# Attention products with V in one run per pair of pairs, and one negated maximum per head

## The chip, the cores and the metric

The kernel runs on one core of a Trainium2 chip. The metric is the device time of one execution in microseconds (us), taken as the median of several runs. Engines are named as in the profile: PE (TensorE, matrix products; PEld is its weight load), DVE (VectorE), ACT (ScalarE), POOL (GpSimd) and SP (SyncE, which issues the DMAs here).

## What is computed

Two transformer blocks in a row on 512 latent tokens and 256 context tokens of width 1024, all in float32. The first block has a layer with full attention (eight latent-attention heads of query width 96, eight grouped-query heads of width 64) and a feed-forward net, then an mLSTM layer and another feed-forward net. The second block has two layers with window attention, a Fourier mix and a short convolution. The change touches only the three attention stages. Cut to what matters there:

```python
def attend(q, k, v):                      # first block: all keys (256 context + 512 latent)
    def block(qi):                        # 128 queries at a time
        s = jnp.einsum('bqgrd,bsgd->bgrqs', qi, k).astype(jnp.float32) * scale
        p = jax.nn.softmax(s, axis=-1).astype(v.dtype)
        return jnp.einsum('bgrqs,bsgd->bqgrd', p, v)
    ...
def sink_softmax(s, sink_b):
    m = jnp.maximum(jnp.max(s, axis=-1, keepdims=True), sink_b)
    e = jnp.exp(s - m)
    return e / (jnp.sum(e, axis=-1, keepdims=True) + jnp.exp(sink_b - m))
def window_attention(q, k, v, kc, vc, sink_b):   # second block: context keys and a band of the latent keys
    ...
        s_loc = jnp.where(valid, s_loc, -jnp.inf)
        p = sink_softmax(jnp.concatenate([s_ctx, s_loc], axis=-1), sink_b).astype(v.dtype)
        return p[..., :nc] @ vc + p[..., nc:] @ vs          # written as einsums
```

A context query sees the 256 context keys only; in the full attention a latent query sees all 768 keys.

## The kernel before

Every engine has its own instruction stream, written out by hand in the order in which it is to run; semaphores join the streams. `step("name", ...)` in the code is the semaphore value that a named step of another engine reaches, and `mark("name", ...)` is the step that raises it. An engine runs its stream strictly in order, so an instruction that waits holds up all that stands behind it on that engine.

An attention stage works through a list of **pairs** (`attn_pairs`, L483). A pair is two heads (s = 0 and 1) for one tile of 128 queries; two pairs in succession make a **block** b (pairs 2b and 2b+1). There are three stages:

- "even", from about 310 to 533 us: 24 pairs of latent attention (per head pair six query tiles: two context tiles with 256 keys, four latent tiles with 768), then 24 pairs of grouped-query attention (8 pairs with 256 keys, then 16 with 768). In the second half the two heads lie in the two halves of the rows of PE (`split`), and their score products run side by side.
- "win0", from about 2165 to 2272 us: 24 pairs of window attention. Besides the keys, one column for the sink. Eight pairs have 256 keys (2 key tiles of 128), eight have 4 key tiles and eight have 5. All are `split`.
- "win1", from about 2521 to 2604 us: 16 pairs, eight with 4 key tiles and eight with 5.

For pair u the steps are: PE makes the scores of both heads into the two PSUM tensors `pairs[0]` and `pairs[1]`, each of two banks of 512 columns (L1221); DVE takes the negated row maximum of each head (`negmax`, L2129); ACT takes the exponentials with the row sum (`exps`, L1669); DVE scales by the reciprocal sum (`scale`, L2155); PE turns the probabilities tile by tile (`turn`, L1270), in four groups per pair (two heads, two halves of the key tiles) through three PSUM banks; ACT evicts three of the groups and DVE the fourth into the buffers `PTE` or `PTW`; PE multiplies with V (`pv`, L1283), both pairs of a block at a time, in two halves of the key tiles, into one PSUM bank `side[0]`; and ACT and DVE carry the result out (`out`).

The order of the streams round this: PE runs, for each u, the scores of u+1, the turn of u, and from u = 2 one half of the product with V of block u // 2 - 1 (L1299 to L1306); ACT runs the eviction of the first group of u, the two exponentials of u+1, then the other two evictions of u (L1703); DVE runs the two maxima of u+1, its eviction of u, and the two scalings of u+1 (L2183). The score tensors have one copy only: the scores of u+1 wait for the exponentials of u (`free_scores`, L1239; with `split` both heads are waited for ahead of the first product, else each head for its own). Block b's products wait for the evictions of its pairs and for the result of block b-1 to be carried out.

`negmax` before the change, for more than 512 columns, takes two maxima, one per bank, and joins them; the first begins when the first bank's scores are there, for which PE raises a mark of its own (`first_bank`, L1235).

Of the kernel before, what the change touches and what calls it, by code (L numbers as in the profile page):

```python
# [18 lines left out]
ALU = mybir.AluOpType  # L19
AF = mybir.ActivationFunctionType  # L20
AX = mybir.AxisListType.X
# [319 lines left out]
def build_program(nc, dram, step):  # L341
# [9 lines left out]
    def sb(name, shape, off, dt=F32):  # L351
        return nc.alloc_sbuf_tensor_at(name, shape, dt, offset=base + int(off * kb))
# [20 lines left out]
    STAT = sb("STAT", [P, 64], rest + 0.0625)  # L373
# [66 lines left out]
    pairs = [ctx.enter_context(nc.psum_tensor(f"pair{i}", [P, D], F32)) for i in range(3)]  # L440
# [89 lines left out]
    def attn_half(x, half):  # L530

        first = x["nt"] - x["nt"] // 2
        return (0, first) if half == 0 else (first, x["nt"])
# [10 lines left out]
    def attn_out():  # L544

        return side[0][:, 0:2 * P]
# [453 lines left out]
    def _(eng):  # L1000
        pe = Engine(eng, "pe_done", step)
# [120 lines left out]
        for p in phases:  # L1122
            if p[0] == "cvec":
                pe.wait_ge(consts_loaded, 16 * 4)
            elif p[0] == "jobs":
# [6 lines left out]
                for stage, j in staged(js):  # L1132
# [54 lines left out]
                    if stage == 2:  # L1187
                        if (j.kind == "qk") or j.kind == "krope":
                            take("side0")
                            pe.wait_ge(*step("scaled", j.n))  # L1190
                            b = KR[0:96, :] if j.kind == "krope" else ring_of[j.more["dst"]][0:j.m, j.more["at"], :]
# [18 lines left out]
            elif p[0] == "attn":  # L1210
                w = p[1]
# [9 lines left out]
                def scores(p):  # L1221
                    x = prs[p]
                    pieces = []
                    for c0, n, k in x["k"]:
                        for a, b in ((c0, min(512, c0 + n)), (max(512, c0), c0 + n)):
                            if a < b:
                                whole = b - a == n
                                pieces.append((a, b, k if whole else [t[:, a - c0:b - c0] for t in k]))
                    last = [None, None]

                    def piece(s, a, b, k, masked):
                        pos = (64 * s, 0) if x["split"] else (0, 0)
                        last[s] = mm(pairs[s][:, a:b], x["q"][s], k[s], start=not masked, stop=True, tile_position=pos)  # L1233

                    def first_bank(s, b):  # L1235
                        if b == 512:
                            last[s].then_inc(*pe.mark("s", w, p, s, 0))

                    def free_scores(s):  # L1239
                        if p:  # L1240
                            pe.wait_ge(*step("exp", w, p - 1, s))

                    if x["split"]:
                        free_scores(0)
                        free_scores(1)
                        for s in range(2):
                            if x["mask"] is not None:
                                mm(pairs[s][:, 0:pieces[0][1]], BAND[:, 0, :], x["mask"], start=True, stop=False)
                            if x["sink"] is not None:
                                mm(pairs[s][:, x["L"]:x["L"] + 2], BAND[:, 3, :], x["sink"][s], start=True, stop=True)  # L1250
                        for n, (a, b, k) in enumerate(pieces):
                            for s in range(2):
                                piece(s, a, b, k, n == 0 and x["mask"] is not None)
                                if x["wide"] > 512:
                                    first_bank(s, b)
                                    if x["L"] == 512:
                                        pe.also("s", w, p, s)
                        for s in range(2):
                            if b > 512 or x["wide"] <= 512:
                                last[s].then_inc(*pe.mark("s", w, p, s))  # L1260
                    else:
                        for s in range(2):
                            free_scores(s)
                            for a, b, k in pieces:
                                piece(s, a, b, k, False)
                                if x["wide"] > 512:
                                    first_bank(s, b)
                            last[s].then_inc(*pe.mark("s", w, p, s))

                def turn(p):  # L1270
                    x = prs[p]
                    for s in range(2):
                        pe.wait_ge(*step("scaled", w, p, s))
                        for half in range(2):
                            c = 4 * p + 2 * s + half
                            if c >= 3:
                                pe.wait_ge(*step("pte", w, c - 3))
                            a, b = attn_half(x, half)
                            for i in range(a, b):
                                ins = nc.tensor.transpose(attn_turned(c)[:, (i - a) * P:(i - a) * P + P], T[2 * (p % 2) + s][:, i * P:i * P + P], IDENT)  # L1280
                            ins.then_inc(*pe.mark("pt", w, c))

                def pv(b, half):  # L1283
                    x = prs[2 * b]
                    out = attn_out()
                    if half == 0 and b >= 1:
                        pe.wait_ge(*step("oread", w, b - 1))
                    for c in range(8 * b + 6 + half, 8 * b - 1, -2):
                        pe.wait_ge(*step("pte", w, c))
                    for i in range(*attn_half(x, half)):  # L1290
                        for s in range(2):
                            pt = (PTE if w == "even" else PTW)[b % 2][:, i, 2 * s:2 * s + 2, :]
                            ins = mm(out[64 * s:64 * s + 64, :], x["v"][s][i], pt, start=i == 0, stop=i == x["nt"] - 1, tile_position=(0, 64 * s))  # L1293
                    if half:
                        ins.then_inc(*pe.mark("pv", w, b))

                n = len(prs)
                scores(0)
                for u in range(n):  # L1299
                    if u + 1 < n:  # L1300
                        scores(u + 1)
                    turn(u)
                    if u >= 2:
                        pv(u // 2 - 1, u % 2)
                for half in range(2):
                    pv(n // 2 - 1, half)  # L1306
                free[0], free[1] = ([("exp", w, n - 1, s)] for s in range(2))
# [451 lines left out]
    def _(eng):  # L1759
        dve = Engine(eng, "dve_done", step)  # L1760
        V = nc.vector
        TT, STT, TS = V.tensor_tensor, V.scalar_tensor_tensor, V.tensor_scalar
# [254 lines left out]
        for pi, p in enumerate(phases):  # L2017
# [16 lines left out]
            elif p[0] == "jobs":  # L2034
                js = p[1]
                for stage, j in staged(js):
                    if stage == 0 and j.kind not in ("mod", "modsum"):
# [6 lines left out]
                        if summed(j) or j.kind == "tokmaj":  # L2044

                            side_jobs = [x for x in js[:i] if x.alt == j.alt and (summed(x) or x.kind == "tokmaj")]
                            last = side_jobs[-1] if side_jobs else None
# [3 lines left out]
                            last = side_jobs[-1] if side_jobs else None  # L2051
# [68 lines left out]
            elif p[0] == "attn":  # L2120
                w = p[1]
# [7 lines left out]
                def negmax(p, s):  # L2129
                    x = prs[p]  # L2130
                    st = 12 * (p % 4)
                    m, nm = [STAT[:, st + 4 * h + s:st + 4 * h + s + 1] for h in range(2)], STAT[:, st + 2 + s:st + 3 + s]
                    if x["wide"] > 512:
                        dve.wait_ge(*step("s", w, p, s, 0))
                        V.tensor_reduce(m[0], pairs[s][:, 0:512], AX, ALU.max).then_inc(*dve.mark())  # L2135
                        dve.wait_ge(*step("s", w, p, s))
                        V.tensor_reduce(m[1], pairs[s][:, 512:x["wide"]], AX, ALU.max).then_inc(*dve.mark())
                        dve.wait_ge(*dve.own())
                        TS(nm, m[0], m[1], -1.0, ALU.max, ALU.mult).then_inc(*dve.mark("nmax", w, p, s))  # L2139
                    else:  # L2140
                        dve.wait_ge(*step("s", w, p, s))
                        V.tensor_reduce(m[0], pairs[s][:, 0:x["wide"]], AX, ALU.max).then_inc(*dve.mark())
                        dve.wait_ge(*dve.own())
                        TS(nm, m[0], -1.0, None, ALU.mult).then_inc(*dve.mark("nmax", w, p, s))  # L2144

                def evict(p, s):
                    x = prs[p]
# [29 lines left out]

                n = len(prs)
                negmax(0, 0)
                negmax(0, 1)  # L2180
                scale(0, 0)
                scale(0, 1)
                for u in range(n):  # L2183
                    if u >= 4 and u % 2 == 0:
                        out(u // 2 - 2)
                    if u + 1 < n:
                        negmax(u + 1, 0)
                        negmax(u + 1, 1)
                    evict(u, 0)
                    if u + 1 < n:  # L2190
                        scale(u + 1, 0)
                        scale(u + 1, 1)
# [9 lines left out]
            elif p[0] == "fourier":  # L2202
# [4 lines left out]
                for f in range(2):  # L2207
                    pr = uses[0] % 2
                    uses[0] += 1
                    for s, at, size in ((0, 0, LAT), (1, LAT, CTX))[0:2 - l]:  # L2210
                        h, c = size // 2, pairs[pr][:, at:at + size // 2 + 1]
# [253 lines left out]
```

## Time and profile before

| | |
|---|---|
| time, median of 3 runs | 2685.76 us (2684.03 to 2691.88) |
| profiled execution, its own time | 2681.82 us |
| span of the profiled execution | 2679.9 us, 34047 instructions |
| busy over the span | PE 92%, PEld 73%, DVE 59%, ACT 35%, POOL 7% |
| chain that ended last, by engine | PE 79%, DVE 12%, ACT 4%, DMA 3% |
| mean granted TensorE clock | 0.965 of full speed |

The profile is of one execution. A row of the timeline gives the start, the duration, the engine, the source line and the operation; "x12" means that twelve instructions were merged into one row, and a bracket tells how long the engine was idle before and what ended the wait. A float32 product of PE counts as two instructions. In the chain of waits a piece lasts until the next piece on the chain begins, so its durations are start to start; in the other views a duration runs to the instruction's own end, which overlaps the next.

### The profile page before, as it was taken

Reading aid. Unit: us, or ns where it says so; the run is one execution under the profiler, and the core shown is the slowest. Engines: PE = TensorE matmul, PEld = TensorE weight load, DVE = VectorE, ACT = ScalarE, POOL = GpSimd, SP = SyncE. Lnnn points to the kernel's source line nnn. Section 1 sums busy time; section 2 is a strip of 40 time slices with the busy share of each in tenths; the row PEclk is TensorE's granted clock in tenths of the full one; section 3 lists DMA queues with packets and bytes.
Section 4 is the critical chain, followed back from the end, with each engine's and each line's share of the span. In section 5 each row is a group of like instructions: output and inputs, shape, how many; then the busy total and the mean of one; then the engine's idle time right before and its main releaser. Section 6 shows DMA issues by size and latency. Waiting matters only on the chain.

```text
span 2679.9 us, 34047 instructions
## 1 busy us (share of the span) xinstructions
PE 2476.7 (92%) x13796; PEld 1966.6 (73%) x13796; DVE 1577.8 (59%) x2723; ACT 930.9 (35%) x1659; POOL 190.3 (7%) x149
## 2 busy tenths in 40 slices
PE   4999898998999999989998889999989989989887
PEld 2875564587888888868886767877768856858765
DVE  4255578837756575665426578877752256363564
ACT  3334455624212121234233332322342145343352
POOL 0000001002101011100000011111100000000010
PEclk8999899998999999999999899999989989999999
DMA  6233200022332332312120144454312110112301
GB/s 228 84 113 110 83 1 1 1 89 77 100 125 97 112 111 87 110 56 63 57 86 1 48 149 155 153 171 150 119 56 61 63 68 1 48 39 87 106 1 63
DMA packets 65998, 223.13 MB, mean 83 GB/s; under 512 B 7216, under 2 KB 10928, under 8 KB 65072
## 3 DMA queue, kind: packets, MB, share of 16 engines
q1 hardware_dynamic: 63648, 214.13, 23.8%
q10 hardware_dynamic: 2192, 6.82, 0.7%
q8 instruction: 109, 1.79, 0.3%
q14 instruction: 49, 0.40, 0.1%
HBM read 218.82 MB, written 2.10 MB: 82 GB/s over the span
## 4 chain that ended last, share of the span: by engine, by line
PE 79%; DVE 12%; ACT 4%; DMA 3%; issue 1%; POOL 1%; SPq 0%; DVEq 0%; ACTq 0%
PE pair L1063 21%; PE pair L1064 20%; PE pair L1065 20%; PE pair L1233 4%; DMA RAW<-in_w 2%; DVE T L1928 2%; PE side L1293 2%; DVE STAT L2135 2%; ACT T L1675 2%; PE pair L1280 1%; DVE ACC L1917 1%; PE pair L1089 1%; PE side L1194 1%; DVE WL L1777 1%; DVE STAT L2139 1%
## 5 line engine op out<-in xcount | busy, mean ns | idle before, releaser
L1063 PE MATMUL pair<-HH,WH 128*128 128x512 f32 (+2 forms) x2496 | 888.4, 356 | 46.2 <-DVE HL L1936 36.3
L1064 PE MATMUL pair<-HL,WH 128*128 128x512 f32 (+2 forms) x2496 | 872.0, 349 | 0.0
L1065 PE MATMUL pair<-HH,WL 128*128 128x512 f32 (+2 forms) x2496 | 871.3, 349 | 0.0
L1777 DVE TENSOR_TENSOR WL<-RAW,WH 128x1024 fp32r<-128x1024 f32 (+4 forms) x286 | 313.2, 1095 | 537.8 <-ACT WH L1392 528.6
L1392 ACT CAST WH<-RAW 128x1024 fp32r<-128x1024 f32 (+4 forms) x286 | 270.5, 946 | 903.6 <-DMA RAW<-in_w 901.7
L1063 PEld LDWEIGHTS pair<-HH,WH 128*128 128x128 f32 (+1 forms) x2496 | 477.1, 191 | 134.2 <-DVE HL L1936 48.9
L1064 PEld LDWEIGHTS pair<-HL,WH 128*128 128x128 f32 (+1 forms) x2496 | 478.7, 192 | 59.7 <-issue 2.6
L1065 PEld LDWEIGHTS pair<-HH,WL 128*128 128x128 f32 (+1 forms) x2496 | 478.0, 192 | 59.7
L1917 DVE SCALAR_TENSOR_TENSOR ACC<-MODW,CVF,ACC 128x512 f32<-128x512 f32 x336 | 305.6, 967 | 0.0
L1063 PE MATMUL pair<-DH,WH 128*128 128x512 f32 (+3 forms) x624 | 227.2, 364 | 11.7 <-POOL DL L2292 10.4
L1064 PE MATMUL pair<-DL,WH 128*128 128x512 f32 (+3 forms) x624 | 220.6, 354 | 0.0
L1065 PE MATMUL pair<-DH,WL 128*128 128x512 f32 (+3 forms) x624 | 220.4, 353 | 0.0
L1063 PEld LDWEIGHTS pair<-DH,WH 128*128 128x128 f32 (+1 forms) x624 | 117.6, 188 | 38.7 <-POOL DL L2292 13.8
L1675 ACT ACTIVATE T<-pair,STAT 128x768 f32<-128x768 f32 (+4 forms) x176 | 127.5, 727 | 27.8 <-DVE STAT L2144 13.2
L1064 PEld LDWEIGHTS pair<-DL,WH 128*128 128x128 f32 (+1 forms) x624 | 117.7, 189 | 16.8
L1065 PEld LDWEIGHTS pair<-DH,WL 128*128 128x128 f32 (+1 forms) x624 | 117.4, 188 | 17.1
L2135 DVE TENSOR_REDUCE STAT<-pair 128x1 f32<-128x512 f32 x128 | 87.8, 686 | 45.4 <-PE pair L1233 45.2
L1845 DVE SCALAR_TENSOR_TENSOR X<-pair,MOD,X 128x512 f32<-128x512 f32 x120 | 75.5, 657 | 55.8 <-PE pair L1065 55.7
L2290 POOL CAST DH<-T 128x768 fp32r<-128x768 f32 (+1 forms) x44 | 44.1, 1002 | 759.6 <-DVE T L1839 533.7
L1280 PE MATMUL pair<-CONST,T 128*128 128x128 f32 x506 | 93.5, 294 | 4.8 <-DVE T L2162 2.3
L2162 DVE TENSOR_SCALAR T<-T,STAT 128x256 f32<-128x256 f32 (+3 forms) x176 | 93.9, 533 | 6.2
L1810 DVE SCALAR_TENSOR_TENSOR T<-pair,PAR,T 128x255 f32<-128x255 f32 (+1 forms) x78 | 51.5, 661 | 77.7 <-ACT T L1458 59.3
(317 smaller groups left out, 2652.6 us busy)
## 6 DMA issues: line engine op xcount, KB each, us to landing
RAW<-in_w SPq DMA_DIRECT2D x249, 512.0 KB, 3.5
MODW<-in_w SPq DMA_DIRECT2D x96, 512.0 KB, 4.3
RAW<-in_w SPq DMA_DIRECT2D x49, 384.0 KB, 3.0
RAW<-in_w SPq DMA_DIRECT2D x16, 256.0 KB, 2.6
DFL<-in_dft_lat ACTq DMA_DIRECT2D x4, 1024.0 KB, 7.5
X<-in_x SPq DMA_DIRECT2D x1, 3072.0 KB, 16.1
out_x<-X SPq DMA_DIRECT2D x8, 256.0 KB, 2.0
RAW<-in_w SPq DMA_DIRECT2D x12, 128.0 KB, 2.0
```

Of the source, the lines that this page charges most:

```text
L1063: mm(out[0:j.m, c:e], wh[k], a, start=k == 0, stop=False)
L1064: mm(out[0:j.m, c:e], wh[k], b, start=False, stop=False)
L1065: ins = mm(out[0:j.m, c:e], wl[k], a, start=False, stop=k == j.k - 1)
L1233: last[s] = mm(pairs[s][:, a:b], x["q"][s], k[s], start=not masked, stop=True, tile_position=pos)
L1280: ins = nc.tensor.transpose(attn_turned(c)[:, (i - a) * P:(i - a) * P + P], T[2 * (p % 2) + s][:, i * P:i * P + P], IDENT)
L1392: nc.scalar.copy(WH[:, j.n % NRING, 0:c], RAW[:, j.n % NRING, 0:c]).then_inc(*act.mark("hi", j.n))
L1675: A(T[2 * (p % 2) + s][:, 0:x["wide"]], pairs[s][:, 0:x["wide"]], AF.Exp, bias=STAT[:, st + 2 + s:st + 3 + s], accum_out=STAT[:, st + 6 + ...
L1777: TT(WL[:, j.n % NRING, 0:c], RAW[:, j.n % NRING, 0:c], WH[:, j.n % NRING, 0:c].bitcast(F32), ALU.subtract).then_inc(*dve.mark("lo", j.n))
L1845: STT(x, pairs[pr][:, a:b], modv(m["blk"], m["gate"] + m["col"], s), x, ALU.mult, ALU.add).then_inc(*dve.mark("xcol", j.n, s))
L1917: STT(acc, w, c, acc, ALU.mult, ALU.add).then_inc(*dve.mark("msum", j.b, k, v))
L2135: V.tensor_reduce(m[0], pairs[s][:, 0:512], AX, ALU.max).then_inc(*dve.mark())
L2162: TS(t, t, STAT[:, st + 10 + s:st + 11 + s], None, ALU.mult).then_inc(*dve.mark("scaled", w, p, s))
```

## The change

On PE, the products with V of a block are no longer issued half by half behind the turns of the two pairs that follow it: for even u nothing is issued, and for odd u both halves, in one run behind the turn of the second pair. The marks for the first bank of scores are gone; one mark per head is raised by its last score product. On DVE, `negmax` is one reduction over all columns of a head, with the sign turned in the same instruction, in place of two reductions and a joining operation (or, for up to 512 columns, a reduction and a multiplication by -1).

```diff
@@ scores (PE)
-                    def first_bank(s, b):
-                        if b == 512:
-                            last[s].then_inc(*pe.mark("s", w, p, s, 0))
...
                         for n, (a, b, k) in enumerate(pieces):
                             for s in range(2):
                                 piece(s, a, b, k, n == 0 and x["mask"] is not None)
-                                if x["wide"] > 512:
-                                    first_bank(s, b)
-                                    if x["L"] == 512:
-                                        pe.also("s", w, p, s)
                         for s in range(2):
-                            if b > 512 or x["wide"] <= 512:
-                                last[s].then_inc(*pe.mark("s", w, p, s))
+                            last[s].then_inc(*pe.mark("s", w, p, s))
                     else:
                         for s in range(2):
                             free_scores(s)
                             for a, b, k in pieces:
                                 piece(s, a, b, k, False)
-                                if x["wide"] > 512:
-                                    first_bank(s, b)
                             last[s].then_inc(*pe.mark("s", w, p, s))
@@ the loop over pairs (PE)
                     turn(u)
-                    if u >= 2:
-                        pv(u // 2 - 1, u % 2)
+                    if u >= 2 and u % 2:
+                        for half in range(2):
+                            pv(u // 2 - 1, half)
@@ negmax (DVE)
-                    m, nm = [STAT[:, st + 4 * h + s:st + 4 * h + s + 1] for h in range(2)], STAT[:, st + 2 + s:st + 3 + s]
-                    if x["wide"] > 512:
-                        dve.wait_ge(*step("s", w, p, s, 0))
-                        V.tensor_reduce(m[0], pairs[s][:, 0:512], AX, ALU.max).then_inc(*dve.mark())
-                        dve.wait_ge(*step("s", w, p, s))
-                        V.tensor_reduce(m[1], pairs[s][:, 512:x["wide"]], AX, ALU.max).then_inc(*dve.mark())
-                        dve.wait_ge(*dve.own())
-                        TS(nm, m[0], m[1], -1.0, ALU.max, ALU.mult).then_inc(*dve.mark("nmax", w, p, s))
-                    else:
-                        dve.wait_ge(*step("s", w, p, s))
-                        V.tensor_reduce(m[0], pairs[s][:, 0:x["wide"]], AX, ALU.max).then_inc(*dve.mark())
-                        dve.wait_ge(*dve.own())
-                        TS(nm, m[0], -1.0, None, ALU.mult).then_inc(*dve.mark("nmax", w, p, s))
+                    nm = STAT[:, st + 2 + s:st + 3 + s]
+                    dve.wait_ge(*step("s", w, p, s))
+                    V.tensor_reduce(nm, pairs[s][:, 0:x["wide"]], AX, ALU.max, negate=True).then_inc(*dve.mark("nmax", w, p, s))
```

## Rows read from the trace of the kernel before

**Rows 1.** Granted clock and busy time by windows (engine busy us, clock, DMA), grouped-query stage.

```profile
445.00:534.00 89.00, 82.27 (x545) 48.96 (x543) 74.17 (x197) 56.58 (x133) 0.00 (x0) 0.96 0.00 1
```

**Rows 2.** Timeline, grouped-query stage: start us, us, engine, line, operation, tiles, count, [idle <-releaser].

```profile
468.30 1.56 PE L1233 MATMUL pair<-GK,GQ 64*128 64x512 f32 x8 [0.25 <-ACT T L1675]
...
469.79 0.55 PE L1280 MATMUL side<-CONST,T 128*128 128x128 f32 x3
...
471.40 1.52 PE L1293 MATMUL side<-PTE,VG 128*64 128x256 f32 x12
...
471.91 0.90 ACT L1675 ACTIVATE T<-pair,STAT 128x768 f32<-128x768 f32 x1 [0.16 <-DVE STAT L2139]
...
473.05 1.56 PE L1233 MATMUL pair<-GK,GQ 64*128 64x512 f32 x8
```

**Rows 3.** One line's instructions: ns min/median/max, first and last start, shapes.

```profile
L2135 DVE TENSOR_REDUCE STAT<-pair x128: 679/683/693, 318.3 to 2597.5; 128x1 f32<-128x512 f32 x128
...
L2142 DVE TENSOR_REDUCE STAT<-pair x48: 408/418/426, 311.8 to 2189.6; 128x1 f32<-128x256 f32 x32, 128x1 f32<-128x257 f32 x16
...
L2144 DVE TENSOR_SCALAR STAT<-STAT x48: 153/153/155, 312.2 to 2190.0; 128x1 f32<-128x1 f32 x48
```

**Rows 4.** Chain of waits, ends of two attention stages: start us, us, what.

```profile
530.12 2.81 PE side L1293 x24
...
2270.33 1.95 PE side L1293 x16
```

**Rows 5.** Timeline of the window stage, query tile with five key tiles.

```profile
2229.44 0.36 PE L1248 MATMUL pair<-BAND 128*128 128x256 f32 x1
...
2231.25 0.77 PE L1280 MATMUL pair<-CONST,T 128*128 128x128 f32 x5
...
2232.30 0.80 ACT L1675 ACTIVATE T<-pair,STAT 128x641 f32<-128x641 f32 x1
...
2232.74 1.08 PE L1293 MATMUL side<-PTW,SV 128*64 128x256 f32 x8
...
2233.35 0.80 ACT L1675 ACTIVATE T<-pair,STAT 128x641 f32<-128x641 f32 x1 [0.16 <-DVE STAT L2139]
...
2234.38 0.36 PE L1248 MATMUL pair<-BAND 128*128 128x256 f32 x1 [0.55 <-ACT T L1675]
```

**Rows 6.** Timeline of the window stage, query tile with four key tiles, PE.

```profile
2205.15 0.30 PE L1248 MATMUL pair<-BAND 128*128 128x128 f32 x1 [1.04 <-ACT T L1675]
...
2206.74 0.44 PE L1280 MATMUL pair<-CONST,T 128*128 128x128 f32 x2
...
2208.02 1.08 PE L1293 MATMUL side<-PTW,SV 128*64 128x256 f32 x8
...
2209.71 0.35 PE L1248 MATMUL pair<-BAND 128*128 128x256 f32 x1 [0.61 <-ACT T L1675]
```

**Rows 7.** Timeline of the latent-attention stage, tiles with 768 keys.

```profile
350.80 2.85 PE L1233 MATMUL pair<-MK,MQ 96*128 96x512 f32 x8
...
354.40 0.90 ACT L1675 ACTIVATE T<-pair,STAT 128x768 f32<-128x768 f32 x1
...
355.62 1.12 PE L1233 MATMUL pair<-MK,MQ 96*128 96x512 f32 x2
```

**Rows 8.** Chain of waits in the latent-attention stage.

```profile
360.50 2.78 PE pair L1233 x8
...
370.15 1.06 PE pair L1233 x4
```

**Rows 9.** Timeline, PE in the window stages: first instruction after a gap.

```profile
2195.50 0.30 PE L1248 MATMUL pair<-BAND 128*128 128x128 f32 x1 [1.37 <-ACT T L1675]
...
2536.50 0.30 PE L1248 MATMUL pair<-BAND 128*128 128x128 f32 x1 [1.63 <-ACT T L1675]
```

**Rows 10.** Busy time by windows, around the second gap; clock is third from the end.

```profile
2537.00:2538.00 1.00, 1.00 (x14) 0.95 (x12) 0.07 (x1) 0.00 (x0) 0.00 (x0) 0.90 0.08 16
...
2541.00:2542.00 1.00, 1.00 (x9) 0.51 (x5) 0.80 (x3) 0.67 (x4) 0.00 (x0) 0.89 0.00 0
```

## The prediction

> **What bounds the kernel now.** The change lies in the three attention stages alone, some 415 of 2680 us, so I read the windows over these stages first, then the chain of waits inside them, then the timeline of one period of each kind of pair. In the grouped-query stage PE is busy 82 of 89 us at 0.96 of full clock [rows 1]: it is close to being the bound, but not quite. One iteration there is the distance between two starts of the scores, 468.30 to 473.05, 4.75 us [rows 2]. PE needs 1.49 for the scores, 1.61 for the turns and about 1.5 for half a block's product with V, 4.6 in all; what ends the iteration is the loop scores, two maxima, second exponential, and the next scores begin 1.14 after that exponential starts [rows 2]. The five-key tiles of the window stages are alike: 4.94 per iteration, the scores released by ACT after 0.55 of idling [rows 5]. The four-key tiles take 4.56, with idle gaps on PE of 0.61 to 1.04 [rows 6]. In the latent-attention stage PE works through: the next scores start 4.82 after the last, with a product with V up to that moment [rows 7], and the chain there is PE pieces only [rows 8]. So in every wide stage **two limits lie side by side**: PE's total work, and the loop over DVE and ACT, which PE cannot run ahead of, since there is one copy of the scores.
>
> **The maxima.** A maximum over 512 columns takes 0.683 us, over 256 it takes 0.418 [rows 3], so 1.035 ns a column. No row shows a reduction across two banks or with the sign turned. From the slope 768 columns cost 0.95, 641 columns 0.82, 513 columns 0.68. From below it cannot cost less than the larger of its two parts (0.68); from above it is their sum, 1.10 for 768. I take the slope, as the columns are what the two rows differ in. The joining operation goes (0.15 for one like it [rows 3]), but DVE now starts when both banks are written, not the first. Behind DVE's later wait stand its eviction and its scalings, which wait for ACT anyway; ACT's exponential is the one that feels it, and it is in the sums below.
>
> **The products with V.** No instruction goes, and no DMA is moved. A whole block of 24 instructions takes 2.81 in one run, one of 16 takes 1.95 [rows 4]: 0.1075 each, 2.38 for 20, and one start-up of about 0.1 saved per block. What moves is where they lie. In an even iteration PE now has scores and turns only, and the loop over DVE and ACT ends last; in an odd one PE has scores, turns and the whole block, and PE ends last. What used to hide the loop's slack is gone in one iteration and overflows in the next. The waits inside the products (evictions, the result of the block before) are older than before and cost nothing; a block's result is complete in the same place as before, so ACT, DVE and the buffers' reuse see no delay.
>
> Grouped-query, 768 keys. Even: scores in at 1.5, two maxima of 0.95 to 3.4, then 1.14 [rows 2]: 4.55, against 4.75. Odd: 1.49 + 1.61 + 2.81 + 0.1 for the switch to the next scores = 6.0. Together 10.55, where two iterations now take 9.5 to 9.6: **+0.9 to 1.0 per block**. Six blocks lie wholly inside: +5.5. The last block's product before the stage ends has nothing beside it and is longer by 1.4; the even iterations at both ends gain 0.2 to 0.3 each. Sum +6.1.
>
> Window, five key tiles. Even: scores in at 1.9 (1.81 to the turns [rows 5], and the last piece's end); the first exponential stays at 2.86, since an eviction stands before it on ACT; the second follows at 3.66 (DVE would allow 3.55) and the scores 1.03 behind it [rows 5]: 4.69. Odd: 1.81 + 1.49 + 2.38 + 0.1 = 5.8. Together 10.5 against 9.87: **+0.6**. Of eight such blocks in the two stages, those with shorter neighbours work out at 0.2 to 0.8; sum +4.4.
>
> Window, four key tiles. Even: scores in at 1.7 (1.59 to the turns [rows 6]), two maxima of 0.68 to 3.07, an exponential and restart of about 0.92 (an estimate: 1.03 less the shorter exponential): 4.0 against 4.56. Odd: 1.59 + 1.28 [rows 6] + 1.95 + 0.1 = 4.9. Together 8.9 against 9.12, so a small gain, and more (0.55 an iteration) at the stage starts, where no or only a short product follows. With +0.9 for the last product of each stage: -1.5 in all.
>
> Latent attention, 768 keys. Here ACT's exponential stands behind the eviction of the first turned group, which PE makes after both heads' scores; it starts 3.60 after the scores [rows 7] whatever DVE does, so the loop is 4.75 (between 4.5 and the 4.82 seen). Per head pair three blocks: a context block's product in the odd iteration, four instructions more than now, 4.82 + 4 x 0.1075 = 5.25, with 4.75 before it: +0.35 over 9.64. The next block, with context scores in its odd iteration, now takes 9.65 [rows 8]; then the even part is 4.75 plus 0.35, as the second head's scores wait for the second exponential, and the odd part 1.06 [rows 8] + 1.46 for the turns (4.82 less 2.78 [rows 8] and 0.58 for a four-instruction product) + 2.81: 10.4, +0.75. The third, +0.1. Four head pairs: +4.8.
>
> Pairs with 256 keys: the multiplication by -1 goes (0.153 [rows 3]), partly behind an eviction on ACT: -1.2 over sixteen pairs.
>
> **Sum without the clock:** 6.1 + 4.4 - 1.5 + 4.8 - 1.2 = +12.6.
>
> **The clock.** In the new even iterations PE idles in one piece: 4.55 less 3.1, some 1.4 us in the grouped-query stage and with five key tiles, where it idles about 0.6 now. In this trace a gap of 1.37 and one of 1.63, each behind a stretch without a product with V or with only a short one, were followed by a fall from 2.4 to 1.2 GHz [rows 9]; the second spell lasted some 3.4 us (0.90 of full clock in the us in which it began, 0.89 in the one in which it ended [rows 10]). A gap of 1.04 was not [rows 6], transposes and product behind it having their usual lengths. The new gaps lie at the lower of the two falls. A spell in an odd iteration, which PE bounds, costs half its length less what falls into waits: 1.4 to 1.7. There are 14 blocks with such a gap. I count five spells, +7, as gaps of this size stand at the edge; none and fourteen are the bounds.
>
> The Trainium skill, "TensorE: Matmul & The Clock Gate", section "A second HAM failure mode: psum-queue depth-cycling", tells that short idling of PE between groups of matmuls can make its clock swing between the two levels; it speaks against this change, and by it every such gap would fall. The trace agrees for gaps of 1.37 and 1.63 and not for 1.04.
>
> **Forecast.** The profiled execution took 2681.82 us, 4 us under the median of the runs and 2 under their lowest. 2681.8 + 12.6 + 7 = 2701.4 against that execution; against the median, 2685.8 + 19.6 = **2705**. Its own range, by the ends above, is 2695 to 2713.
>
> **Rivals.** (1) The clock falls in nearly every gap: fourteen spells of 1.5 give +21, 2685.8 + 12.6 + 21 = 2719. For it: both gaps over 1.3 us fell. Against: both came after thinner stretches than these. (2) A wash: PE's ends are modelled, so the odd iterations may be 0.4 shorter than I sum, and the even ones end earlier by as much as the maxima gain; 30 wide blocks at 0.4 take 12 of the 20 back, 2693 or less. (3) Faster: PE is not what ends the odd iterations, because its true work per block is 1.4 us below the rows, and the loop over DVE and ACT bounds every iteration. Then only its gain counts: 0.2 for 16 grouped-query pairs, 0.25 for 16 five-key and 0.55 for 16 four-key pairs, -16, 2670. It decides where scores, turns and a whole block come below about 4.6; the chain of PE pieces in the latent stage [rows 8] speaks against. (4) The one-pass maximum isn't cheaper: at 1.10 for 768 columns nothing of the loop's gain is left, 50 wide pairs lose 0.1 to 0.3 each, +8 on the forecast, 2713.
>
> **Chances.** Forecast 0.5, rival 1 0.15, rival 2 0.22, rival 3 0.08, rival 4 0.05. A measurement can tell about 0.3%, 8 us. Slower by more: forecast, rivals 1 and 4 and a little of 2, 0.72; within: 0.20; faster: 0.08. The range reaches down into the wash and up to the falling clock: 2686 to 2719.
>
> **What would show it.** Right: in the profile after, starts of the scores alternate, about 4.55 and 6.0 in the grouped-query stage, 4.7 and 5.8 with five key tiles; PE idles 1.2 to 1.5 ahead of every second scores, released by ACT's exponential, and not at all ahead of the others; a reduction over 768 columns at 0.95. Granted clock under 1.00 in the stretches 452 to 528 and 2216 to 2250 would show the spells. Wrong: equal iterations of 4.5 (rival 3), or a maximum over 1.05 us (rival 4).

## The result, and the profile after

| | before | changed |
|---|---|---|
| median of runs taken side by side | 2685.68 us (2683.17 to 2693.58, 8 runs) | 2697.47 us (2691.04 to 2703.22, 8 runs) |
| ratio of times, 95% interval | 1 | 1.0029 [1.0016, 1.0042], so +7.8 us of 2685.7 |
| span of the profiled execution | 2679.9 us | 2697.2 us |
| the three attention stages, in these executions | 222.5 + 107.2 + 82.8 = 412.5 | 232.4 + 110.5 + 83.5 = 426.4 |
| all the rest of the span | 2267.4 | 2270.8 |

The change makes the kernel slower, by about 0.3%. The two medians lie 11.8 us apart; the ratio of the runs taken side by side makes it +7.8, where +19.6 was forecast. The time itself lies in the forecast's own range, 2695 to 2713. An attention stage is counted here from its first score product to the end of its last product with V.

The page of the changed kernel (engines: busy us, share of the span, instructions; then the chain that ended last, by engine):

```profile
span 2697.2 us, 33743 instructions
...
PE 2482.2 (92%) x13796; PEld 1977.3 (73%) x13796; DVE 1540.4 (57%) x2419; ACT 923.2 (34%) x1659; POOL 190.7 (7%) x149
...
PE 82%; DVE 9%; ACT 5%; DMA 3%; POOL 1%; issue 1%; SPq 0%; DVEq 0%; ACTq 0%
```

DVE has 304 instructions and some 37 us less to do, and of the chain its share falls from 12 to 9%: the cheaper maximum is real. PE's work is the same (2476.7 before), yet its share of the chain rises from 79 to 82%.

Groups by line and shape (count, busy us, mean ns of one, idle before): the new maximum. These answer to [rows 3].

```profile
L2124 DVE TENSOR_REDUCE STAT<-pair 128x1 f32<-128x768 f32 x64 | 59.8, 955 | 30.8 <-PE pair L1233 30.8
...
L2124 DVE TENSOR_REDUCE STAT<-pair 128x1 f32<-128x641 f32 x32 | 24.9, 820 | 22.9 <-PE pair L1233 22.9
...
L2124 DVE TENSOR_REDUCE STAT<-pair 128x1 f32<-128x513 f32 x32 | 20.6, 687 | 20.3 <-PE pair L1233 20.3
```

The slope of [rows 3] holds across the border of the banks and with the sign turned: 0.955, 0.820 and 0.687 us, where 0.95, 0.82 and 0.68 were forecast.

Timeline of PE over one block of the grouped-query stage (start, us, line, operation, count, idle before and who ended it), which answers to [rows 2]:

```profile
478.93 1.56 PE L1233 MATMUL pair<-GK,GQ 64*128 64x512 f32 x8
...
483.53 1.56 PE L1233 MATMUL pair<-GK,GQ 64*128 64x512 f32 x8 [1.44 <-ACT T L1665]
...
486.63 2.81 PE L1282 MATMUL side<-PTE,VG 128*64 128x256 f32 x24
489.37 1.13 PE L1233 MATMUL pair<-GK,GQ 64*128 64x512 f32 x4
```

The even iteration takes 483.53 - 478.93 = 4.60 us and its end is an idle gap of 1.44 that ACT ends; the odd one takes 489.37 - 483.53 = 5.84 and has no gap. The chain of waits over the same block (start, us, what) shows the two limits taking turns:

```profile
479.00 1.49 PE pair L1233 x8
480.49 0.49 PE pair L1269 x3
480.98 0.02 issue
481.00 0.49 ACT PTE L1675
481.49 0.02 issue
481.51 1.88 ACT T L1665 x4
483.39 0.14 issue
483.53 1.56 PE pair L1233 x8
485.09 0.48 PE pair L1269 x3
485.57 0.33 PE side L1269 x3
485.90 0.80 PE pair L1269 x6
486.70 2.74 PE side L1282 x24
489.44 1.49 PE pair L1233 x8
```

In the even half ACT's eviction and exponentials (481.00 to 483.39) carry the chain while PE idles; in the odd half it is PE pieces only, the whole block's product last among them.

The granted clock over the stretch of these blocks, and over the five-key stretch of the first window stage (the clock is third from the end of a line; 1.00 is 2.4 GHz, 0.50 is 1.2):

```profile
458.00:536.00 78.00, 65.36 (x460) 40.86 (x457) 59.83 (x119) 50.75 (x119) 0.00 (x0) 1.00 0.00 1
2214.00:2284.00 70.00, 60.33 (x493) 44.56 (x490) 48.58 (x113) 38.38 (x106) 0.00 (x0) 1.00 0.00 1
```

Full clock in both, and in the same two windows of the second and third trace of the changed kernel: not one of the spells on which the prediction put 7 us. The clock was low at the starts of the stages and somewhere between 440 and 458 us, among the last grouped-query pairs with 256 keys, as in every trace of before. It fell at two more places, each in two of the three traces of the changed kernel. One is the first four-key pair of win0. PE's timeline at the 256-key pairs of the second trace, then at this place in the first trace:

```profile
447.35 0.70 PE L1233 MATMUL pair<-GK,GQ 64*128 64x256 f32 x4 [1.36 <-ACT T L1665]
...
449.01 1.97 PE L1282 MATMUL side<-PTE,VG 128*64 128x256 f32 x8
```

```profile
2207.92 0.30 PE L1244 MATMUL pair<-BAND 128*128 128x128 f32 x1 [0.70 <-ACT T L1665]
...
2208.43 1.99 PE L1233 MATMUL pair<-SK,SQT 64*128 64x128 f32 x12
```

Eight products with V take 1.97 us for 1.08 at full clock, twelve score products 1.99 for 1.15; the iteration at 2207.92 takes 4.85 where four-key ones take 4.0. The other place is in win1, behind two four-key iterations that have no product yet. Windows of one iteration each, from the third trace, whose gap on PE is 1.07 us and less:

```profile
2549.54:2553.54 4.00, 2.90 (x24) 2.27 (x25) 2.82 (x8) 2.34 (x8) 0.00 (x0) 1.00 0.02 5
2553.54:2557.66 4.12, 3.50 (x24) 2.92 (x25) 2.91 (x8) 2.27 (x8) 0.00 (x0) 0.71 0.01 2
2557.66:2564.42 6.76, 6.76 (x40) 5.14 (x40) 3.75 (x9) 2.90 (x9) 0.00 (x0) 0.67 0.00 0
```

The third iteration takes 6.76 where the second trace, without the spell, has 4.96 in that place; the first trace has 6.82. So two of three traces hold one such spell, worth 1.8 to 1.9 us, behind gaps that I had held to be safe.

### The profile page after: what moved, and what is told of

Its sections match the earlier page's. It is cut to its first block, busy times and chain, and to the rows that moved or that the text cites. A ratio compares the mean times of both kernels' runs of the same rounds, so it can differ in the third digit from the quotient of the medians.

```text
span 2697.2 us, 33743 instructions
## 1 busy us (share of the span) xinstructions
PE 2482.2 (92%) x13796; PEld 1977.3 (73%) x13796; DVE 1540.4 (57%) x2419; ACT 923.2 (34%) x1659; POOL 190.7 (7%) x149
## 3 DMA queue, kind: packets, MB, share of 16 engines
q10 hardware_dynamic: 2192, 6.82, 0.7%
## 4 chain that ended last, share of the span: by engine, by line
PE 82%; DVE 9%; ACT 5%; DMA 3%; POOL 1%; issue 1%; SPq 0%; DVEq 0%; ACTq 0%
PE pair L1063 21%; PE pair L1064 20%; PE pair L1065 20%; PE pair L1233 5%; PE side L1282 3%; ACT T L1665 2%; DMA RAW<-in_w 2%; DVE T L1918 2%; PE pair L1269 2%; DVE ACC L1907 1%; PE pair L1089 1%; PE side L1269 1%; PE side L1194 1%; DVE WL L1767 1%; PE side L1037 1%
## 5 line engine op out<-in xcount | busy, mean ns | idle before, releaser
L1063 PE MATMUL pair<-DH,WH 128*128 128x512 f32 (+3 forms) x624 | 228.8, 367 | 11.5 <-POOL DL L2272 10.4
L2124 DVE TENSOR_REDUCE STAT<-pair 128x1 f32<-128x768 f32 (+4 forms) x176 | 124.0, 736 | 99.3 <-PE pair L1233 99.1
```

The lines of the kernel that those rows point to most:

```text
L1063: mm(out[0:j.m, c:e], wh[k], a, start=k == 0, stop=False)
L2124: V.tensor_reduce(nm, pairs[s][:, 0:x["wide"]], AX, ALU.max, negate=True).then_inc(*dve.mark("nmax", w, p, s))
```

## The experiments

**The changed kernel again**, in more rounds, beside the three below.

> The changed kernel once more. Theory (iterations alternate, the clock keeps its level inside the stages): 8 to 14 us over before, granted clock 1.00 from 460 to 530 us and from 2215 to 2280, low only at the stage starts and round 440 to 457. Rival (short low spells of the clock in the long gaps come and go from run to run and make the spread of the times): some second below 1.00 inside those stretches, in this run or another.

Measured: 2694.63 us (2691.84 to 2703.50, 12 runs) against 2690.99 (2685.28 to 2701.20, 17 runs), ratio 1.0013 [1.0001, 1.0026]. The sign is the same, the size about half of the first. The kernel before spread over 16 us in this company, its time falling as its mean granted clock rose, from 2701.2 at 0.956 to 2685.3 at 0.964. All 20 runs of the changed kernel have a median of 2695.6, all 25 of the one before 2690.0: +5.7. I take +4 to +11 as what is known (+11 is what the traces below show). The clock kept its level in the two stretches that the expectation names.

**Each part alone.** One kernel has the new maximum with the products in halves as before; the other has the products in one run with the old maxima (and their marks).

```diff
@@ max_only: the changed kernel, loop over pairs (PE)
-                    if u >= 2 and u % 2:
-                        for half in range(2):
-                            pv(u // 2 - 1, half)
+                    if u >= 2:
+                        pv(u // 2 - 1, u % 2)
@@ run_only: the kernel before, the same lines the other way
-                    if u >= 2:
-                        pv(u // 2 - 1, u % 2)
+                    if u >= 2 and u % 2:
+                        for half in range(2):
+                            pv(u // 2 - 1, half)
```

> Only the one negated maximum per head; products with V in halves as before. Theory (two limits side by side, the maxima are in the loop of DVE and ACT): four-key iterations fall from 4.56 to about 4.0 (some 14 of them, -7), five-key odd iterations from 4.93 to 4.7 (-2), grouped-query iterations from 4.8 to PE's own 4.65 (-2), 256-key pairs -1, latent attention 0: 2673 to 2676, 10 to 13 us under before. Rival (the loop is not what ends an iteration): within 3 us of before.

> Only the products with V in one run behind the second pair; maxima as before. Theory: even iterations stay at the loop's old time (4.75 grouped-query, 4.93 five keys, 4.56 four keys), odd ones are PE's sum (5.9, 5.7, 4.9), latent attention +1 per head pair: about +24, 2710. Rival (the two parts add up to nothing more than the run's cost, the maxima give nothing): +8 to +14, as the whole change.

Measured: the maximum alone 2671.43 us (2669.48 to 2673.66, 6 runs), ratio 0.9924 [0.9906, 0.9942], faster than both kernels; the run alone 2721.33 (2719.30 to 2727.04, 4 runs), ratio 1.0111 [1.0090, 1.0132]. Together -0.76% and +1.11% make +0.35%, near the whole's +0.13 to +0.29%: the change is two parts of opposite sign, and both are larger than I expected. The chain of the kernel with the maximum alone says why its gain was larger:

```profile
473.45 1.52 PE pair L1233 x8
474.97 0.48 PE pair L1269 x3
475.45 0.33 PE side L1269 x3
475.78 0.80 PE pair L1269 x6
476.58 1.45 PE side L1282 x12
478.03 1.52 PE pair L1233 x8
```

From 464 us on, every grouped-query iteration is 4.58 us of PE pieces (1.52 + 1.61 + 1.45) and nothing else, where before they took 4.75 and 4.86 (4.80 on average); I had expected 4.65. The loop over DVE and ACT has slipped just beneath PE's work: the first wide pairs, with less beside them, take the same 4.57 to 4.58 while PE idles for up to 1.48. With five keys iterations take 4.61 and 4.74 against 4.93, and there ACT still ends every second one, with 0.19 of idling on PE. Against the mean of the three traces of before, the wide grouped-query pairs take 4.5 us less in all and the five-key pairs 4.6, where I had put 2 on each. The run alone keeps the slow loop in the even iteration (4.78) and has the same 5.84 in the odd one: 10.62 a block against 9.61. Its seven longest gaps among the grouped-query pairs with 768 keys are 1.58 to 1.69 us long, and behind none of them did the clock fall. With four and five keys its gaps on PE are of the same size, 1.56 to 1.63 us, and there its clock fell behind seven of twelve. The timeline of PE in both stages, and a window behind each of the last two gaps:

```profile
485.82 1.56 PE L1233 MATMUL pair<-GK,GQ 64*128 64x512 f32 x8 [1.61 <-ACT T L1676]
...
2239.37 0.36 PE L1248 MATMUL pair<-BAND 128*128 128x256 f32 x1 [1.56 <-ACT T L1676]
...
2239.94 2.50 PE L1233 MATMUL pair<-SK,SQT 64*128 64x256 f32 x12
...
2251.06 0.36 PE L1248 MATMUL pair<-BAND 128*128 128x256 f32 x1 [1.56 <-ACT T L1676]
...
2251.58 1.35 PE L1233 MATMUL pair<-SK,SQT 64*128 64x256 f32 x12
```

```profile
2241.00:2242.00 1.00, 1.00 (x8) 0.83 (x6) 0.00 (x0) 0.00 (x0) 0.00 (x0) 0.50 0.00 0
...
2252.00:2253.00 1.00, 1.00 (x13) 0.81 (x10) 0.26 (x1) 0.00 (x0) 0.00 (x0) 1.00 0.08 16
```

Of two gaps of the same 1.56 us, one is followed by half clock (the twelve score products take 2.50 for 1.35) and the next is not. The iteration with the fall takes 6.73, the other 5.61. Seven of them, and a start of win1 at half clock for 20 us where the traces of before have some 7, are of the size of what the run alone cost beyond the expectation (+30 us against +24); they were not added up.

**Is it the long odd run that keeps the clock up?** The changed kernel with each block's product cut to its first key tile, except in the last two blocks of a stage. It leaves out most products with V, so its time is only read for where the clock falls.

```diff
@@ pv (PE), the changed kernel
-                    for i in range(*attn_half(x, half)):
+                    for i in (range(*attn_half(x, half)) if b >= len(prs) // 2 - 2 else range(0, 1) if half == 0 else range(0)):
...
```

> The changed kernel with the products with V cut to the first key tile of each block, but for the last two blocks of a stage: no odd iteration has a long run, every iteration has a gap on PE of about 1.2 to 1.5 us. It leaves out most of the products with V. Rival A (the length of the gap alone decides): the clock stays at 1.00 inside the stages, as in the changed kernel, and iterations are 4.55 grouped-query, 4.7 five keys, 4.0 four keys. Rival B (what PE did in the microseconds round the gap decides, and the long run of the odd iteration is what keeps the clock up): the clock falls again and again in the grouped-query and window stages, below 0.9 in the mean from 460 us on.

Measured: 2659.66 us in one execution. Gaps in the grouped-query stage, PE's timeline and the window:

```profile
480.41 1.56 PE L1233 MATMUL pair<-GK,GQ 64*128 64x512 f32 x8 [1.41 <-ACT T L1667]
...
489.56 1.56 PE L1233 MATMUL pair<-GK,GQ 64*128 64x512 f32 x8 [1.41 <-ACT T L1667]
...
498.71 1.56 PE L1233 MATMUL pair<-GK,GQ 64*128 64x512 f32 x8 [1.41 <-ACT T L1667]
```

```profile
462.00:508.00 46.00, 34.66 (x221) 21.58 (x222) 39.01 (x78) 32.74 (x77) 0.00 (x0) 1.00 0.00 1
```

The gaps are as long as in the whole change, PE is busy 34.7 of 46 us in place of 65.4 of 78, and the clock stays full. So the heavy odd iteration isn't what protects these gaps in the grouped-query stage. The window stages speak less clearly: there the clock fell behind one of eight gaps of 1.20 to 1.21 us (at 2231.42, an iteration of 4.96 for 4.0), where the changed kernel in its three traces has none in 24.

**How long must a gap be?** The changed kernel with the maxima of odd pairs taken twice, for both heads or for the second head only. Nothing else differs; DVE is later by two reductions or one, so PE's gap grows by about 1.9 or 0.95.

```diff
@@ negmax (DVE), the changed kernel; gap: p % 2; gap_half: p % 2 and s
                     dve.wait_ge(*step("s", w, p, s))
+                    if p % 2:
+                        V.tensor_reduce(nm, pairs[s][:, 0:x["wide"]], AX, ALU.max, negate=True).then_inc(*dve.mark())
+                        dve.wait_ge(*dve.own())
                     V.tensor_reduce(nm, pairs[s][:, 0:x["wide"]], AX, ALU.max, negate=True).then_inc(*dve.mark("nmax", w, p, s))
```

> The changed kernel with the maximum of every odd pair taken twice, so that the even iterations are longer by up to two maxima (1.9 us for 768 columns) and PE's gap there grows from about 1.4 to 3.3 us, while the odd iterations stay full. If the length of the gap decides, the clock now falls behind most of these gaps and the odd iterations grow from 5.8 to 7 or more in the grouped-query stage, mean clock there under 0.9. If a full odd iteration keeps the clock up whatever the gap, even iterations are 6.4 to 6.5, odd ones stay 5.84, and the clock is 1.00 from 460 us on.

> As the kernel with the doubled maxima, but the maximum is doubled for the second head of every odd pair only, so that PE's gap in the even grouped-query iterations is about 2.3 us, between the 1.41 to 1.44 that let the clock stand and the 3.37 to 3.41 that let it fall in five of eight. If the fall begins below 2.3, odd iterations of 7 us or more appear in the grouped-query stage and the mean clock from 460 us on is under 0.95; if it begins above, even iterations are 5.5, odd ones 5.84 throughout, at 1.00.

Measured: 2791.88 us for both heads, 2746.99 for one, one execution each. PE's timeline with one head doubled, then with both:

```profile
479.50 1.56 PE L1233 MATMUL pair<-GK,GQ 64*128 64x512 f32 x8 [2.38 <-ACT T L1665]
490.91 2.27 PE L1233 MATMUL pair<-GK,GQ 64*128 64x512 f32 x8 [2.41 <-ACT T L1665]
503.81 1.56 PE L1233 MATMUL pair<-GK,GQ 64*128 64x512 f32 x8 [2.41 <-ACT T L1665]
```

```profile
481.65 2.58 PE L1233 MATMUL pair<-GK,GQ 64*128 64x512 f32 x8 [3.37 <-ACT T L1665]
494.03 1.56 PE L1233 MATMUL pair<-GK,GQ 64*128 64x512 f32 x8 [3.37 <-ACT T L1665]
506.43 2.93 PE L1233 MATMUL pair<-GK,GQ 64*128 64x512 f32 x8 [3.40 <-ACT T L1665]
```

Scores that take 1.56 run at full clock, those of 2.27 to 2.93 mostly at half. Over the whole grouped-query stage the clock fell behind three of seven gaps of 2.4 us (at 490.91, 515.22 and 528.13), and behind six of seven gaps of 3.4 (all but 494.03; the five of eight in the second expectation is a miscount). Of eight odd iterations with a whole block's product in which it fell, seven took 7.2 to 7.3 in place of 5.84 and one 8.6. So a spell costs 1.4 to 1.5 as a rule, as forecast (1.4 to 1.7), and once 2.8. The mechanism on which the term stood exists, then, in this stage too, but at gaps longer than the change makes.

**How firm is the base?** Two more traces of the kernel before, and a third of the changed one, unedited.

> The kernel before once more, for a second trace of it: its other executions took 2683 to 2701 us at a mean granted clock of 0.956 to 0.964, the trace that the sum was made on 2681.8 at 0.965. Theory: the usual execution has low spells of the clock in the attention stages that the first trace lacks, so that the three stages take 415 to 425 us together where they took 412.5, and the rest 2266 to 2269 as before. Rival: the stages take 412 to 414 and the rest is what varies.

> A third trace of the kernel before, with the same question: sum of the three attention stages against 412.5, the rest against 2267.4, and in which windows the clock is under 1.00.

> A third trace of the changed kernel: the three attention stages together 424 to 428 us where the three traces of before have 412.5, 416.6 and 416.3; grouped-query iterations 4.60 and 5.84, five-key ones 4.61 and 5.61; no low clock from 460 to 540 us and none among the five-key pairs.

Measured: 2688.07, 2687.72 and 2701.08 us. The three attention stages, in order:

```text
                 even   win0   win1    sum    rest of the span
before          222.5  107.2   82.8   412.5   2267.4
before again    225.0  108.5   83.1   416.6   2269.7
before, third   221.3  110.5   84.6   416.3   2269.6
changed         232.4  110.5   83.5   426.4   2270.8
changed again   233.0  110.2   81.6   424.8   2268.0
changed, third  233.0  110.5   83.5   427.1   2272.1
max alone       214.0  104.7   80.4   399.1   2269.6
run alone       235.9  122.8   92.3   451.0   2266.5
```

Means: 415.1 before, 426.1 changed, so **+11.0**, all of it in the stage "even" (+9.9) and win0 (+1.7), with win1 at -0.6; the rest of the span doesn't move beyond its own spread. Against the same mean the one trace of the maximum alone is at -16, that of the run alone at +36. The trace on which the prediction was made is the shortest of its three by 4 us. Much of that is the granted clock at the start of a stage. In the second trace it is "even", where the clock came back 20 us into the stage and not 12. In the third it is win0, which starts at 2165.1, 2169.9 and 2166.1 us; windows of the first, second and third trace of before:

```profile
2180.00:2196.00 16.00, 12.38 (x82) 6.97 (x78) 12.57 (x50) 8.97 (x35) 0.00 (x0) 1.00 0.01 1
```

```profile
2180.00:2196.00 16.00, 14.81 (x70) 7.70 (x70) 11.05 (x45) 7.77 (x34) 0.00 (x0) 0.75 0.01 2
```

```profile
2180.00:2196.00 16.00, 15.48 (x63) 7.64 (x63) 10.32 (x43) 7.42 (x32) 0.00 (x0) 0.60 0.00 1
```

The stage starts at half clock each time; full clock comes 15, 17 or 27 us into the stage, and an iteration with 256 keys takes up to 3.97 until then and 2.90 after. In the three traces of the changed kernel it came back 27 to 28 us into it. And the gap of 1.37 in [rows 9], behind which the clock fell, occurs in all three traces of before (1.37, 1.37 and 1.38): the iteration behind it took 5.09, 5.51 and 4.56 us, so twice the clock fell and once not.

The third trace of the changed kernel came out as expected (427.1; 4.60 and 5.84, 4.61 and 5.61) but for the clock: the first five-key iteration of win1 is the one of 6.76 above.

## Why the prediction was right and where it was wrong

**The failing step is the term "The clock", +7 for five spells.** The gaps came as foretold in place and releaser, 1.41 to 1.44 us in the grouped-query stage and 1.21 with five keys (some 1.4 was forecast for both), seven and eight of them in each trace. In three traces, 45 gaps, none was followed by a fall. I had made a rate out of two gaps of [rows 9] and carried it to other iterations. The second and third trace of before show that the nearer of the two falls only sometimes, and the kernel with the short products shows that less work around a gap of 1.41 doesn't bring the fall in the grouped-query stage. I also counted only spells that would be new, and none that would go: the gaps of [rows 9] are 1.07 or less in the changed kernel, and spells at 0.70 in win0 and at 1.07 in win1, which I had taken for safe by [rows 6], stand in their place. Against iterations of the same kind without a fall, the falls among the four-key and five-key pairs cost 1.2, 1.9 and 2.4 us in the three traces of before and 2.7, 0 and 2.8 in those of the changed kernel, 1.8 on average in both: nothing in place of +7. Falls become common among the wide grouped-query pairs only at 2.4 us (3 of 7) and 3.4 us (6 of 7).

Without this term the forecast is 2685.8 + 12.6 = 2698.4, and 2697.47 was measured; that this is so near is luck, for the comparisons of runs themselves give +7.8 and +3.5. The passage of the Trainium skill cited with the term ("TensorE: Matmul & The Clock Gate", "A second HAM failure mode: psum-queue depth-cycling") tells of a clock that swings where PE idles shortly and often between groups of matmuls. It names no length, and doesn't say, as the prediction has it, that every such gap would fall. The traces here show no swing behind those 45 gaps, and falls behind some other short ones, from 0.70 to 1.63 us. Rival 1, a fall in every gap, is out by the same traces.

**The maxima: right.** All three sizes within 1% (the joining operation that went takes 0.21, not the 0.15 of the one like it); rival 4 is out.

**The steady sums: right in kind, a little too high.** Predicted and measured, per block or period, us:

| | predicted | measured | change predicted | change measured |
|---|---|---|---|---|
| grouped-query, even / odd | 4.55 / 6.0 | 4.60 / 5.84 | +0.9 to 1.0 | +0.83 (10.44 for 9.61) |
| five keys, even / odd | 4.69 / 5.8 | 4.61 / 5.60 | +0.6 | +0.34 (10.21 for 9.87) |
| four keys, even | 4.0 | 4.00 to 4.04 | -0.56 | -0.52 to -0.56 |
| latent, context block | 4.75 / 5.25 | 4.64 / 5.25 | +0.35 | +0.25 (9.89 for 9.64) |
| latent, next block | 10.4 | 4.64 + 5.71 = 10.35 | +0.75 | +0.70 |
| latent, third | | 2.06 + 6.33 = 8.39 | +0.1 | +0.04 (8.35 before) |
| end of the grouped-query stage | | 12.82 for 11.80 | +1.4 | +1.02 |
| end of a window stage | | 9.70 for 9.42 | +0.9 | +0.28 |

Odd iterations where PE alone bounds are 0.16 to 0.2 shorter than my sums, for one reason that the chain shows: 1.49 + 1.61 + 2.74 = 5.84. I had used the product's own duration, 2.81, which overlaps the next, and then added 0.1 for the switch; start to start it is 2.74 with the switch in it. Five keys: 1.81 + 1.49 + 2.31 = 5.61. That is the small true part of rival 2; its wash needed 0.4 in each. By the time alone rival 2 is not out: it ends at 2693 or less, +7, and the runs give +7.8 and +3.5. It is the iterations that speak against it.

In the even grouped-query iterations the path is not quite the one that I summed. I went by DVE's second maximum, which does end 3.41 us after the start of the scores, as summed; but the chain goes by ACT's eviction and first exponential, which hold the second one back some 0.06 longer. The two paths are all but equal, and the sum was 0.05 short.

**The sum without the clock: +12.6 predicted, +11.0 measured** between the means of the traces, which have the clock in them. By parts, each from the first scores of its kind to those of the next or the stage's last product, us:

| | predicted | before, mean of three | changed, mean of three | measured |
|---|---|---|---|---|
| latent attention | +4.8 | 111.9 | 115.6 | +3.7 |
| grouped-query, 768 keys | +6.1 | 84.6 | 89.6 | +5.0 |
| window, four and five keys | +2.9 | 164.8 | 163.5 | -1.2 |
| 256 keys (grouped-query, win0) | -1.2 | 53.8 | 57.4 | +3.5 |

So the nearness of the two sums is in part luck: the window pairs came out 4 us under, the 256-key pairs nearly 5 over. Of the 3.5 us, 2.3 are in win0, by its slow start of 27 to 28 us each time. In the grouped-query stage the last latent blocks' products fall among 256-key pairs, and four iterations there take 14.03 for 12.36; the prediction has no term for it. (Its 6.1 for the wide grouped-query pairs is itself a little under its terms: 5.5 + 1.4 less twice 0.2 to 0.3 is 6.3 to 6.5.) Rival 3 is out (odd iterations are 5.84, not 4.6).

**The base.** I made the sum against one profiled execution and moved it to the median of three runs. Other traces of the same kernel have 4 us more in the attention stages, much of it by the clock at a stage's start. That cost the argument nothing here, but a term of 7 us cannot be read from one trace when the three stages move by 4 by themselves.

**The split, which the prediction didn't give.** Its loops said that the maximum helps the loop over DVE and ACT and the run costs PE's balance; the parts alone show -20 and +30. The prediction already had PE's need at "4.6 in all" per grouped-query iteration; the kernel with the maximum alone sits at 4.58. I read the two limits side by side and still didn't ask what the maximum would bring without the run.

**What stays open.** The comparisons of runs give +3.5 and +7.8, the traces +11.0 (and, by the means of their own times, 2698.3 against 2685.9, +12.4). Six traces are few beside a spread of 16 us; where the rest of the difference between them lies was not traced beyond the granted clock. What besides a gap's length decides whether the clock falls is not settled. The same 1.37 and the same 1.56 both fell and didn't in the window stages. 0.70 and 1.07 fell there in two of three traces, and 1.36 and 1.37 fell among the 256-key grouped-query pairs, while 1.41 with PE busy 34.7 of 46 us and 1.61 in the run alone did not among the wide ones. Nor is it settled whether the changed kernel's slow start of win0 (27 us in all three traces, against 15, 17 and 27) belongs to the change: the kernel with the maximum alone also keeps the long iterations (3.94 to 3.97) until its first four-key pair, and the run alone has a slow start of 27 us too.

## What to carry to other kernels

Where two limits lie side by side in a loop (here PE's 4.6 us and 4.75 for the loop through DVE and ACT, with one copy of the scores), gathering work into every second iteration makes the time the sum of the larger limit in each: 4.60 + 5.84, although PE's work per pair of iterations is 9.2 or less. Make the other limit shorter and leave the work evenly spread: the maximum alone, 0.9924 of the time before, is the version to keep. And split a change of two parts on paper as well as on the chip, for a sum near zero can hide a gain of 20 us.

## What the runs showed of the hardware

- One reduction by DVE over two PSUM banks, with the sign turned, costs what its columns cost: 0.687 us for 513, 0.820 for 641, 0.955 for 768. Two reductions and a joining operation over 768 columns took 0.60 + 0.34 + 0.03 + 0.21 = 1.18 in the chain of the run alone.
- Joining two halves of 12 products into a run of 24 saves PE 2 x 1.45 - 2.74 = 0.16 us a block, start to start. That is all that the run brings.
- The granted clock: no fall behind 45 gaps of 1.20 to 1.44 us in steady iterations of the changed kernel, nor behind seven of 1.58 to 1.69 in the grouped-query stage of the run alone. A fall behind some gaps of 0.70, 1.07, 1.37, 1.56 and 1.63 in the window stages and of 1.36 and 1.37 among 256-key grouped-query pairs, behind 3 of 7 of 2.4 us and 6 of 7 of 3.4 us. So the length of a gap by itself did not tell whether the clock would fall.
